# First token group loaded in four pieces, squares moved behind the second group, constant products at the start (8-core hybrid decoder step)

## The edit

The first token group comes in four pieces of two blocks instead of two of four, each ahead of the kv weight unit that is multiplied with it; ScalarE, VectorE and TensorE follow this order. ScalarE makes the high parts of the first half of group 1 ahead of both squares of group 0, and its second half behind them. VectorE makes the low parts of that first half ahead of the sum of group 0's squares, and the second half behind it. TensorE's `sum_squares(0)` stands behind tile 3 instead of ahead of it. TensorE multiplies a constant matrix with itself, 12 times at the very start, 3 times once the first token piece is there and twice once the first high weights are there; the results are not read.

```diff
@@ -230,6 +230,12 @@
     mean, one, eps = sb("mean", [P, P]), sb("one", [1, 1]), sb("eps", [P, 1])
 
     NG, HK = len(GROUP_TILES), KD // 2
+    PIECES = (4, 2, 2)
+
+    def piece(i, h):
+        n = KD // PIECES[i]
+        return range(h * n, (h + 1) * n)
+
     groups = [group_cols(i) for i in range(NG)]
     span = [cols.stop - cols.start for cols in groups]
     raw_at = -(-g.raw_at // 32) * 32
@@ -297,13 +303,13 @@
         sp.dma_start(attn_g[:, :], a["attn_g"]).then_inc(S["gain"], 16)
 
         def tokens(i, h):
-            at = KD * groups[i].start + h * HK * span[i]
-            sp.dma_start(x_raw[i][:, h * HK:(h + 1) * HK, :].rearrange("p k r -> p (k r)"), a["xT"][:, at:at + HK * span[i]]).then_inc(S[f"x{i}{h}"], 16)
-
-        for h in range(2):
+            ks = piece(i, h)
+            at = KD * groups[i].start + ks.start * span[i]
+            sp.dma_start(x_raw[i][:, ks.start:ks.stop, :].rearrange("p k r -> p (k r)"), a["xT"][:, at:at + len(ks) * span[i]]).then_inc(S[f"x{i}{h}"], 16)
+
+        for h in range(PIECES[0]):
             tokens(0, h)
-            weights(2 * h)
-            weights(2 * h + 1)
+            weights(h)
         for i in range(1, NG):
             for h in range(2):
                 tokens(i, h)
@@ -366,7 +372,7 @@
 
         def token_high(i, h):
             act.wait_ge(S[f"x{i}{h}"], 16)
-            for k in range(h * HK, (h + 1) * HK):
+            for k in piece(i, h):
                 act.activation(x_hi[:, k, groups[i]], x_raw[i][:, k, :], ACT.Copy, scale=attn_g[:, k:k + 1]).then_inc(S["x_hi_done"], 1)
 
         def squares(i, h):
@@ -402,12 +408,12 @@
                 act.wait_ge(S["junk"], t + 1)
 
         act.wait_ge(S["gain"], 16)
-        for h in range(2):
+        for h in range(PIECES[0]):
             token_high(0, h)
-            high(2 * h)
-            high(2 * h + 1)
-            squares(0, h)
+            high(h)
         token_high(1, 0)
+        squares(0, 0)
+        squares(0, 1)
         token_high(1, 1)
         token_high(2, 0)
         token_rstd(0)
@@ -509,12 +515,11 @@
             refined(chain, dve, rbc[:, groups[i]], sum_of(i), EPS, acc[:, groups[i]]).then_inc(S["rbc_done"], 1)
 
         dve.wait_ge(S["gain"], 16)
-        for h in range(2):
+        for h in range(PIECES[0]):
             token_low(0, h)
-            low(2 * h)
-            low(2 * h + 1)
+            low(h)
+        token_low(1, 0)
         added(0)
-        token_low(1, 0)
         token_low(1, 1)
         token_low(2, 0)
         token_rstd(0)
@@ -637,15 +642,23 @@
                 ins = pe.matmul(ps[0:rows(t), 2, AT_RCOL + t:AT_RCOL + t + 1], rbc[0:1, cols_of(t)], one[:, :], start=True, stop=True)
             ins.then_inc(S["rcol_ready"], 1)
 
+        def warm_up(n):
+            for _ in range(n):
+                pe.matmul(ps[:, 2, 0:P], mean[:, :], mean[:, :], start=True, stop=True)
+
         pe.wait_ge(S["cleared"], 1)
+        warm_up(12)
+        pe.wait_ge(S["x00"], 16)
+        warm_up(3)
+        pe.wait_ge(S["hi_done"], 1)
+        warm_up(2)
         for m in range(4):
             pe.wait_ge(S["lo_done"], at_unit["kv", m] + 1)
-            pe.wait_ge(S["x_lo_done"], HK * (m // 2 + 1))
+            pe.wait_ge(S["x_lo_done"], piece(0, m).stop)
             for t in range(*GROUP_TILES[0]):
                 ins = latents(t, m)
                 if m == 3:
                     ins.then_inc(S["kv_ready"], 1)
-        sum_squares(0)
         for t in range(GROUP_TILES[1][0], NT):
             i = [first for first, _ in GROUP_TILES].index(t) if t in [first for first, _ in GROUP_TILES] else None
             if t >= len(KV_BANKS):
@@ -655,6 +668,8 @@
                     pe.wait_ge(S["x_lo_done"], KD * i + HK * (m // 2 + 1))
                 ins = latents(t, m)
             ins.then_inc(S["kv_ready"], 1)
+            if t == GROUP_TILES[1][0]:
+                sum_squares(0)
             if t == 4:
                 turn_rstd(0)
             if t == 5:
```

## What the kernel has to compute

```python
def rmsnorm(x, g):
    xf = x.astype(jnp.float32)
    r = lax.rsqrt(jnp.mean(xf * xf, axis=-1, keepdims=True) + EPS)
    return (xf * r * g.astype(jnp.float32)).astype(x.dtype)

def project(x, g, w):
    return jnp.split(rmsnorm(x, g) @ w, IN_SPLITS, axis=-1)
...
        z, xbc, dt_raw, c_q, c_kv, kr_raw = project(hp, attn_norm_g[l], w_in[l])
```

## The kernel as it stood

| | |
|---|---|
| median of the timed runs | 471.0 us |
| the profiled execution, slowest core's time | 469.18 us |
| its span in the trace (core 5) | 467.4 us |
| spans of the 8 cores | 460.9 to 467.4 us |
| TensorE busy over the span | 437.7 us (94%) |
| VectorE, ScalarE busy | 234.5 us (50%), 184.9 us (40%) |
| first product of TensorE | starts at 10.92 us |
| DMA engines, 11.0 to 13.7 us and 13.7 to 22.0 us | busy 0.98 and 0.99, 325 and 320 GB/s |
| TensorE busy, 11 to 110 us | 99.0 of 99.0 us |
| granted TensorE clock, 0 to 75 us | 1.00 |

### One profiled run, no edit

One profiled execution on the slowest core, in us unless ns is written; L12 is line 12 of the kernel. 1 busy time (PEld: TensorE's weight loads), 2 busy tenths in 40 slices (PEclk: granted clock), 3 DMA queues, 4 the chain that ended last, 5 costly groups with the idle time before them and its releaser, 6 DMA issues. The chain is left out here.

```text
span 467.4 us, 7787 instructions; the slowest of 8 cores (460.9 to 467.4 us)
## 1 busy us (share of the span) xinstructions
PE 437.7 (94%) x3152; PEld 380.0 (81%) x3152; DVE 234.5 (50%) x492; ACT 184.9 (40%) x406; POOL 17.3 (4%) x45
## 2 busy tenths in 40 slices
PE   0999999999977998899999998899999999999996
PEld 0999999996556787677878755577999999999996
DVE  2975199968444455576666744556373111111112
ACT  4886553326744365766667221453130000000000
POOL 0000120000060200000000000000000000000000
PEclk9999999999987998999999988799999999999999
DMA  7965033213178920000000000799999998991001
GB/s 204 322 172 133 0 119 106 92 46 115 45 34 100 264 59 1 11 1 1 1 13 1 1 1 13 243 313 317 344 334 344 286 282 284 287 304 44 1 2 45
DMA packets 14018, 61.79 MB, mean 132 GB/s; under 512 B 5577, under 2 KB 6749, under 8 KB 10333
## 3 DMA queue, kind: packets, MB, share of 16 engines
q1 hardware_dynamic: 13262, 56.57, 38.9%
q0 software_dynamic: 720, 4.72, 6.4%
HBM read 60.31 MB, written 0.98 MB: 131 GB/s over the span
## 5 line engine op out<-in xcount | busy, mean ns | idle before, releaser
L2056 PE MATMUL ps<-f_nT,f_wgu 128*128 128x129 f32 x704 | 80.9, 274 | 0.4 <-DVE f_nT L1938 0.3
L2056 PEld LDWEIGHTS ps<-f_nT,f_wgu 128*128 128x128 f32 x704 | 79.6, 191 | 0.8 <-DVE f_nT L1938 0.8
L617 PE MATMUL ps<-p_w_hi,p_x_hi 128*128 128x296 f32 (+3 forms) x104 | 35.6, 342 | 10.9 <-DVE p_w_lo L490 10.9
L1867 ACT ACTIVATE f_pr<-f_pr 128x258 f32<-128x258 f32 x11 | 4.6, 418 | 97.9 <-DVE f_pr L1948 97.9
L2067 PE MATMUL ps<-f_pr,f_wdn 128*128 128x129 f32 x352 | 40.9, 274 | 0.0
L2067 PEld LDWEIGHTS ps<-f_pr,f_wdn 128*128 128x128 f32 x352 | 40.1, 191 | 0.0
L617 PE MATMUL ps<-p_x_hi,p_w_hi 128*128 128x384 f32 (+1 forms) x120 | 39.0, 325 | 0.0
L617 PE MATMUL ps<-p_x_hi,p_w_lo 128*128 128x384 f32 (+1 forms) x120 | 38.6, 322 | 0.0
L617 PE MATMUL ps<-p_x_lo,p_w_hi 128*128 128x384 f32 (+1 forms) x120 | 38.4, 320 | 0.0
L1419 PE MATMUL ps<-e_wup_hi,k_latT_hi 128*128 128x512 f32 (+1 forms) x80 | 36.0, 450 | 0.7 <-ACT k_ksq L1023 0.5
L617 PE MATMUL ps<-p_w_lo,p_x_hi 128*128 128x296 f32 (+3 forms) x104 | 34.7, 333 | 0.0
(11 more groups left out here) (402 smaller groups left out, 793.9 us busy)
## 6 DMA issues: line engine op xcount, KB each, us to landing
f_wgu<-w_gu SPq DMA_DIRECT2D x11, 2048.0 KB, 14.8
f_wdn<-w_dn SPq DMA_DIRECT2D x11, 1024.0 KB, 8.3
f_wout<-w_out SPq DMA_DIRECT2D x1, 4096.0 KB, 17.0
p_x_raw<-xT SPq DMA_DIRECT2D x4, 768.0 KB, 14.0
e_heads_a<-w_units SPq DMA_DIRECT2D x6, 512.0 KB, 4.0
p_raw_w<-w_units SPq DMA_DIRECT2D x5, 512.0 KB, 4.8
p_raw_q<-w_units SPq DMA_DIRECT2D x4, 512.0 KB, 4.9
e_heads_a<-w_uq SPq DMA_DIRECT2D x1, 1152.0 KB, 5.3
```

The lines of the kernel that those rows point to most:

```text
L617: ins = pe.matmul(dst, *((ws, xs) if turned else (xs, ws)), start=first and m == 0, stop=last and m == 2)
L1867: act.activation(th, gr, ACT.Tanh, scale=0.5).then_inc(S["g_tanh"], 1)
L2056: ins = pe.matmul(ps[:, ff_bank(i, half), b * TK:(b + 1) * TK], wgu[i % RING][:, k, cols], nT[:, k, :], start=(k == 0), stop=(k == KD - 1))
```

## On the chip

Slower: a run takes 0.75% more time than it did.

The changed kernel took 475.43 us in the median, the kernel before 471.45 us beside it (23 runs each). The ratio is 1.0075, with a 95% interval of 1.0049 to 1.0101: about 3.5 us slower. The profiled execution took 474.85 us; its slowest core, core 7, has a span of 473.1 us, and the cores span 465.9 to 473.1 us.

What follows compares the result with a forecast made beforehand. TensorE was taken to bound the first stage. The early start is given back; 1.4 us late plus 1.2 us of slow products, less 0.3 us, was put at 1.5 to 2.5 us more: 472.9 us, range 470.6 to 474.9.

Steps and rivals of the forecast that it cites:

- The start gains 3 us: TensorE's group 0: earlier first product and full pace from the start, ending it near 18.9 instead of 21.99 us.
- 1.7 and 1.2 us: Start of TensorE: 1.7 us from less load and fewer high parts before the first product, 1.2 us from full pace.
- Nothing of it stays: Tile 3 in group 1: TensorE idles 4.7 us until VectorE's low parts at 25.3 us, giving the early gain back.
- The second half starts 1.4 us late: Tile 3 on TensorE: low parts ready at 25.3 us, where before it reached this half at 23.9 us without waiting.
- The clock behind the gap costs 1.2 us: Tile 3 on TensorE: the 12 products behind the idle time run slower and lose about 1.2 us more.
- 0.3 us are saved: TensorE around tile 3: moving `sum_squares(0)` behind the tile takes 0.3 us off the loss.
- within 0.5%: Whole kernel time: chance 0.54 for a change this small, against 0.08 for faster and 0.38 for slower.
- The strongest way to the other side: Group 1's load: halves land some 2.5 us earlier, the gap closes, time 469.0 us; no chance of its own given.

## Afterwards

### Why the prediction was wrong

**The main cause of the loss is the new order of group 0's squares and sums, which makes TensorE wait for VectorE in the middle of tile 3, the first tile of group 1.** On ScalarE 2.1 us of squares, and on VectorE 2.5 us of additions, now stand in front of the low parts that the second half of this tile (its last four of eight blocks of depth, 12 of its 24 products) needs. With everything else of the change kept and only the order taken back, the kernel took 0.9957 of the time before instead of 1.0075, and on the slowest core of the changed kernel, core 7, the second half began at 22.76 instead of 26.23 us. The order alone, without the early start, cost only about 1.6 us (ratio 1.0033). The two do not add up, 1.6 us lost and 2.0 us gained, to the 3.5 us lost: behind the new order the early start gains nothing and lengthens TensorE's wait, from at most 2.3 us to 4.05 us on all eight cores of its first profile, and the clock, which had fallen on one core with the order alone, falls on all eight.

The steps can be followed in the profiles, in us, as means of the 8 cores. The mark is the start of ScalarE's logarithm of group 2's sum, the end of this part of the stage; "arrival" is ScalarE's first high part of group 1.

| kernel | arrival | second half of tile 3 starts | mark | from the second half to the mark |
|---|---|---|---|---|
| before | 16.6 | 24.7 | 49.1 | 24.4 |
| changed | 16.9 | 25.8 | 52.6 | 26.8 |
| changed, on another chip | 16.1 | 25.0 | 51.7 | 26.7 |
| changed, the wait filled with constant products | 16.1 | 25.2 | 50.1 | 25.0 |
| the same on the other chip | 16.1 | 25.0 | 50.0 | 25.0 |
| before, with the new order alone | 16.0 | 24.9 | 50.1 | 25.2 |
| before, with the constant products alone | 15.8 | 23.4 | 47.8 | 24.4 |
| changed, with the order taken back | 16.5 | 22.9 | 47.4 | 24.5 |

The steps of the prediction, one by one:

- *The start gains 3 us.* Right in sum: group 0's products ended at 19.5 instead of 22.8 us on average, and they followed at 0.14 us instead of 0.25 us. (The prediction's own terms, 1.7 and 1.2 us from 21.99 us, give 19.1 and not the 18.9 it states.)
- *Nothing of it stays, because the second half of tile 3 waits for VectorE.* Right, and shown: the kernel with the order alone, without the early start, and the whole change with its clock kept up reached the mark at the same time (50.1 us). With the new order the second half starts 8.9 us after the arrival, 0.06 us behind the last low part that it needs from VectorE, whether TensorE started early or not (9.1 us in the first kernel with the wait filled, where the filling overran on one core). What counts is when VectorE is done; an earlier TensorE only waits longer.
- *The second half starts 1.4 us late.* It started at 25.8 instead of 24.7 us, 1.05 us late. The prediction compared 25.3 with 23.9 us, from one core that was among the earliest; that core's own trace has 24.09 us, so 23.9 was a little low too. The wait was 4.05 us and not 4.7, because tile 3 itself began at 19.8 and not at 19.0 us.
- *The clock behind the gap costs 1.2 us.* **This is the first of the two terms that were mis-sized.** From the start of the second half to the mark the changed kernel needed 26.8 us, and 25.0 us with the gap filled: the clock cost 1.9 us (1.3 to 2.4 by core), and 1.8 us by the pair on the other chip. The half pace was charged to the 12 products behind the gap only; on core 7 it held for 5.3 us, over the product of the sums and six products of the next tile.
- *0.3 us are saved because the product of group 0's sums (`sum_squares(0)`) moved behind tile 3.* **This is the second, and its sign was wrong.** Ahead of tile 3 the product would have run in time in which TensorE waits anyway; behind it, it comes on top. The stretch from the second half to the mark grew by it: 24.4 us before, 25.0 us with the gap filled, and 25.0 us too with the order alone on the seven cores whose clock stayed up, 0.6 us more (the product takes about 0.45 us of it, the restart 0.1 us); with the order taken back it was 24.5 us.

So the mark moved by 1.05 + 1.9 + 0.6 = 3.5 us. That these three make up the whole is no proof of them, since they are parts of one stretch; the filled gap and the order alone are what separates the last two. The prediction's terms gave 2.3 us and its stated time only 1.9 us. The ratio of 1.0075 on its base of 471.0 us is 474.5 us, near the top of the predicted range, 470.6 to 474.9 us; the median of 475.4 us lies 0.5 us above it. The chances leaned to "within 0.5%" for the same reason: a term had been subtracted that had to be added.

The clock's share is shown up to the mark only. In the time of the slowest core the filled gap brought nothing that the few runs show (470.7 to 474.5 us against 471.1 and 473.1 us beside it). So the agreement of 3.5 us at the mark and 3.5 us in the time does not prove that each of the three terms reaches the end.

The strongest way to the other side, that group 1 lands 2.5 us earlier with the loads interleaved, did not happen: its first high parts start between 15.9 and 17.4 us on the eight cores, between 16.2 and 17.0 before.

### What to carry to other kernels

When an early start is bought for one engine, follow the order of the engines that feed it to the next place where it waits, and take the later of the two times: a gain ahead of such a wait is not banked, it only lengthens the gap. Work that can be done any time (squares, sums) belongs into the feeder's idle time before the next data land, not in front of what the bottleneck needs next. The gap of about 4 us on TensorE had to be charged with all that ran slowly behind it until the clock was back, and a piece moved from ahead of a gap to behind it counts in full.

### What was not expected of the hardware

The clock can fall after work has resumed. On core 5 of the changed kernel the gap ended at 25.62 us, nine products ran 0.14 us apart, and only then the pace halved, until 30.1 us:

```profile
25.62 0.40 PE L622 MATMUL ps<-p_w_hi,p_x_hi 128*128 128x296 f32 x1 [4.06 <-DVE p_x_lo L502]
25.86 0.30 PE L622 MATMUL ps<-p_w_lo,p_x_hi 128*128 128x296 f32 x1
...
26.81 0.40 PE L622 MATMUL ps<-p_w_hi,p_x_lo 128*128 128x296 f32 x1
27.00 0.45 PE L622 MATMUL ps<-p_w_hi,p_x_hi 128*128 128x296 f32 x1
27.25 0.45 PE L622 MATMUL ps<-p_w_lo,p_x_hi 128*128 128x296 f32 x1
```

```profile
13.10 0.45 PE L617 MATMUL ps<-p_w_hi,p_x_hi 128*128 128x296 f32 x1
13.35 0.45 PE L617 MATMUL ps<-p_w_lo,p_x_hi 128*128 128x296 f32 x1
...
13.84 0.30 PE L617 MATMUL ps<-p_w_hi,p_x_hi 128*128 128x296 f32 x1
13.98 0.30 PE L617 MATMUL ps<-p_w_lo,p_x_hi 128*128 128x296 f32 x1
```
